# Expert stage: the first block's tokens by a one-hot product from on-chip memory, the row factor on ScalarE, and two expert numbers ahead of the rest

**Profile.** How to read it: one execution, slowest core, us unless ns; L and a number is a source line. 1 busy time by engine, 2 the same in 40 slices (tenths; PEclk the granted TensorE clock), 3 DMA queues, 4 the chain that set the end, 5 groups by cost and what they waited for, 6 DMA issues and landing times.

```text
span 4193.9 us, 60007 instructions
## 1 busy us (share of the span) xinstructions
PE 3988.4 (95%) x24968; PEld 3081.6 (73%) x24968; DVE 2537.5 (61%) x4303; ACT 1954.1 (47%) x3242; POOL 238.7 (6%) x215
## 2 busy tenths in 40 slices
PE   7999899999988899989999989999999999799998
PEld 5755678886867688868777667778787776577786
DVE  4277489985265799954446955444544459655444
ACT  3256378884354688842233434322323334343222
POOL 0033100000021000010000000000000000000000
PEclk9999899999999899999999999999999999999999
DMA  5455199982200999932222101222222231012221
GB/s 233 172 201 202 66 426 408 408 362 106 87 22 6 395 415 409 394 135 81 101 86 91 41 23 44 98 81 96 91 101 90 77 110 46 3 49 93 83 98 66
DMA packets 63720, 638.88 MB, mean 152 GB/s; under 512 B 6695, under 2 KB 6951, under 8 KB 28888
## 3 DMA queue, kind: packets, MB, share of 16 engines
q1 hardware_dynamic: 47896, 578.42, 35.1%
q0 software_dynamic: 8928, 32.51, 2.1%
q10 hardware_dynamic: 6624, 24.12, 1.4%
HBM read 604.57 MB, written 35.69 MB: 153 GB/s over the span
## 4 chain that ended last, share of the span: by engine, by line
PE 83%; DVE 9%; ACT 4%; issue 2%; DMA 1%; POOL 0%; DVEq 0%; POOLq 0%; SPq 0%; ACTq 0%
PE ps L363 14%; PE ps L367 14%; PE ps L368 14%; PE ps L1477 4%; PE ps L1479 4%; PE ps L1478 4%; PE ps L1497 2%; PE ps L1499 2%; PE ps L1498 2%; DVE wbuf_r L344 2%; PE ps L594 1%; PE ps L387 1%; PE ps L1052 1%; PE ps L1034 1%; PE ps L388 1%
## 5 line engine op out<-in xcount | busy, mean ns | idle before, releaser
L367 PE MATMUL ps<-arena_r,wbuf_r 128*128 128x512 f32 x2784 | 1114.2, 400 | 0.0
L344 DVE TENSOR_TENSOR wbuf_r<-slot,wbuf_r 128x512 fp32r<-128x512 f32 (+2 forms) x824 | 588.8, 722 | 700.1 <-ACT wbuf_r L334 691.3
L363 PE MATMUL ps<-hT_r,wbuf_r 128*128 128x512 f32 x2112 | 854.0, 404 | 15.3 <-DVE arena_r L484 10.7
L368 PE MATMUL ps<-hT_r,wbuf_r 128*128 128x512 f32 x2112 | 840.7, 398 | 0.0
L334 ACT ACTIVATE wbuf_r<-slot 128x512 fp32r<-128x512 f32 (+2 forms) x824 | 500.9, 614 | 674.7 <-PE ps L368 598.7
L367 PEld LDWEIGHTS ps<-arena_r,wbuf_r 128*128 128x128 f32 x2784 | 525.6, 189 | 128.4 <-issue 2.6
L363 PEld LDWEIGHTS ps<-hT_r,wbuf_r 128*128 128x128 f32 x2112 | 399.7, 189 | 136.6 <-DVE arena_r L484 18.8
L368 PEld LDWEIGHTS ps<-hT_r,wbuf_r 128*128 128x128 f32 x2112 | 400.2, 190 | 99.7
L363 PE MATMUL ps<-arena_r,wbuf_r 128*128 128x512 f32 x704 | 282.2, 401 | 0.4
L368 PE MATMUL ps<-arena_r,wbuf_r 128*128 128x512 f32 x672 | 266.5, 397 | 0.0
L1372 DVE TENSOR_TENSOR wbuf_r<-arena,wbuf_r 128x1024 fp32r<-128x1024 f32 x164 | 195.7, 1219 | 46.6 <-ACT wbuf_r L1365 46.1
(11 more groups left out here) (564 smaller groups left out, 6874.1 us busy)
## 6 DMA issues: line engine op xcount, KB each, us to landing
arena<-in_moe SPq DMA_DIRECT2D x82, 2048.0 KB, 10.8
slot<-in_moe SPq DMA_DIRECT2D x54, 2048.0 KB, 10.7
slot<-in_gu SPq DMA_DIRECT2D x40, 2048.0 KB, 7.7
slot<-in_ada SPq DMA_DIRECT2D x20, 2048.0 KB, 7.6
slot<-in_down SPq DMA_DIRECT2D x16, 2048.0 KB, 7.8
slot<-in_win SPq DMA_DIRECT2D x12, 2048.0 KB, 7.7
yrow<-arena ACTq DMA_DIRECT2D x46, 512.0 KB, 10.8
slot<-in_hgrn SPq DMA_DIRECT2D x8, 2048.0 KB, 7.9
```

What stands on the lines that cost most here:

```text
L344: v.tensor_tensor(lo[:, 0:w], src[:, off:off + w], hi[:, 0:w].bitcast(F32), ALU.subtract) \
L363: p.matmul(bank, hi[:, cs], rh[:, k, :], start=k == 0, stop=False, skip_group_check=True)
L367: p.matmul(bank, hi[:, cs], rl[:, k, :], start=False, stop=False, skip_group_check=True)
L368: t = p.matmul(bank, lo[:, cs], rh[:, k, :], start=False, stop=k == kt - 1, skip_group_check=True)
```

**Old kernel.**

| quantity | value |
|---|---|
| time, median of 3 runs (lowest to highest) | 4195.17 us (4195.1 to 4196.57) |
| time of the profiled execution, and its span | 4195.72 us, 4193.9 us |
| busy share of the span: PE, PEld, DVE, ACT, POOL | 95%, 73%, 61%, 47%, 6% |
| mean granted clock of TensorE over the span | 0.975 |
| granted clock 490 to 500, 500 to 510, 510 to 520, 520 to 530 us | 0.84, 0.55, 0.79, 0.53 |
| GB/s moved in 500 to 510, 510 to 520, 520 to 530, 530 to 540 us | 162, 299, 416, 429 |
| 560 to 940 us (expert blocks, first layer): PE busy, DVE busy, DMA share, GB/s | 379.76 us of 380, 344.39 us, 0.98, 400 |
| 1420 to 1790 us (second layer): the same | 370.00 us of 370, 335.52 us, 0.98, 402 |
| start of the sums of squares on PE, first and second layer | 486.95, 1347.87 us |
| start of the first expert matmul (line 1477), first and second layer | 523.49, 1384.68 us |

**Computes.**

```python
shift, scale, gate = jnp.split(mod[1], 3, axis=-1)
h = rms_norm(x, norm_g[layer, 1]) * (1.0 + scale[:, None, :]) + shift[:, None, :]
y = hier_moe(h, ...)
x = x + gate[:, None, :] * y

def hier_moe(h, w_router_group, w_router_expert, w1, w3, w2):
    ...
    grp = jnp.argmax(p_group, axis=-1)                       # 4 groups
    ...
    top_p, top_i = lax.top_k(jax.nn.softmax(e_logits, axis=-1), MOE_TOP_K)   # 2 of 4 experts
    expert = grp[:, None] * MOE_EXPERTS_PER_GROUP + top_i
    y = grouped_expert_ffn(tok, expert, weight, w1, w3, w2)

def grouped_expert_ffn(tok, expert, weight, w1, w3, w2):
    # the 1024 (token, expert) pairs sorted by expert, each expert's run padded to blocks of 128: 23 blocks
    ...
    def expert_block(args):
        xblk, e = args
        return (jax.nn.silu(xblk @ w1[e]) * (xblk @ w3[e])) @ w2[e]
    yb = lax.map(expert_block, (xb, blk_e)).reshape(p, d)
    ...
```

**Change tried.** The shift is no longer added by DVE: a matmul of `turned_root` (the identity scaled by the root of the mean square) with the shift's row is added onto the transposed rows in PSUM, and ACT multiplies the sum by the factor. The first block's turned tokens come from a product of the rows in SBUF with a one-hot matrix `hit`, 32 fp32 matmuls of 128x128x128, in place of store, gather and transposes; blocks 1 to 22 are gathered as before. The numbers of the first two blocks' experts are computed right after the ends of the runs, the others and the mixing weights in step 1 of the block loop; the first weight matrix is issued after the two numbers, its second half behind the stores of the rows. The slots' places are computed in units of blocks with fewer instructions. The part of the sums of squares that GpSimd has ready moves ahead of the last tile's logits. Six filling matmuls that waited for the rows become three behind the index product. Allocation of buffers is left out below, as are removed helper lines.

```diff
                     sp.wait_ge(*e)
-                if (b, i) == (0, 2):
+                if (b, i) == (1, 0):
+                    sp.wait_ge(*pe.at(n, "row", 3, 1))
+                if (b, i) == (1, 1):
                     sp.wait_ge(*tokens_out.at(n, "all"))
+                    sp.wait_ge(*pe.at(n, "x turned", 0, 1))
                 src = T["moe"][bass.ds(expert[b] + 16 * m.l, 1), i, :, :].rearrange("a p c -> (a p) c")
 ...
                         js = slice(j * 1024, j * 1024 + 1024)
-                        if j == 2:
-                            sp.wait_ge(*gathered[0].at(n, 0))
                         s.dma_start(dst[:, js], src[:, js]).then_inc(*first_in[j].mark(n))
+                        if j == 1:
+                            for t4 in range(4):
+                                sp.wait_ge(*act.at(n, "row", t4, 1))
+                                s.dma_start(hrow[t4 * 128:t4 * 128 + 128, :], m.rows[:, t4, :]) \
+                                    .then_inc(*tokens_out.mark(n, "all"))
                     return
 ...
             def up(b):
+                if b == 2:
+                    sp.wait_ge(*dve.at(n, "experts"))
                 expert[b] = s.value_load(m.ebi[0:1, b:b + 1], min_val=0, max_val=15)
 ...
             bank = m.first.buf("logits")
+            if k == 7:
+                pe.wait_ge(*pool.at(n, "sum", 6))
+                for t4 in range(4):
+                    p.matmul(bank[:, 80 + t4:81 + t4], m.acc[:, t4 * 128:t4 * 128 + 128], ones[:, 0:1], start=False,
+                             stop=False, skip_group_check=True)
             pe.wait_ge(*act.at(n, "h", k))
 ...
             bank = m.first.buf("logits")
-            for part in range(2):
-                pe.wait_ge(*(act.at(n, "sq", 7) if part else pool.at(n, "sum", 6)))
-                src = m.sq[1] if part else m.acc
-                for t4 in range(4):
-                    t = p.matmul(bank[:, 80 + t4:81 + t4], src[:, t4 * 128:t4 * 128 + 128], ones[:, 0:1], start=False,
-                                 stop=part == 1, skip_group_check=True)
+            pe.wait_ge(*act.at(n, "sq", 7))
+            for t4 in range(4):
+                t = p.matmul(bank[:, 80 + t4:81 + t4], m.sq[1][:, t4 * 128:t4 * 128 + 128], ones[:, 0:1], start=False,
+                             stop=True, skip_group_check=True)
             t.then_inc(*pe.mark(n, "sums"))
 ...
                 for hf in range(2):
-                    bank = m.rps.take((t4, hf), (dve, n, "row", t4, hf))
+                    bank = m.rps.take((t4, hf), (act, n, "row", t4, hf))
                     for e in m.rps.before((t4, hf)):
 ...
                     for k in range(4):
-                        t = p.transpose(bank[:, k * 128:k * 128 + 128], m.h[:, hf * 4 + k, t4 * 128:t4 * 128 + 128], ident)
-                    t.then_inc(*pe.mark(n, "row", t4, hf))
+                        p.matmul(bank[:, k * 128:k * 128 + 128], m.h[:, hf * 4 + k, t4 * 128:t4 * 128 + 128], ident,
+                                 start=k == 0, stop=False, is_transpose=True, skip_group_check=True)
+
+            def shifted(t4):
+                pe.wait_ge(*act.at(n, "turned root", t4))
+                for hf in range(2):
+                    pe.wait_ge(*act.at(n, "shift row", hf))
+                    p.matmul(m.rps.buf((t4, hf)), m.turned_root[:, t4, :], m.shift_row[:, hf * 512:hf * 512 + 512],
+                             start=False, stop=True, skip_group_check=True).then_inc(*pe.mark(n, "row", t4, hf))
             for t4 in range(3):
                 rows(t4)
+            shifted(0)
             bank = m.second.take("ranks", (dve, n, "slots"))
 ...
             t.then_inc(*pe.mark(n, "ranks"))
+            shifted(1)
+            shifted(2)
             rows(3)
-            bank = m.first.take("index", (dve, n, "index"))
-            for e in m.first.before("index"):
+            shifted(3)
+            banks_x = [m.second.take(("x", 0), (dve, n, "x lo", 0, 0)), m.first.take(("x", 1), (dve, n, "x lo", 0, 1))]
+            for e in m.second.before(("x", 0)) + m.first.before(("x", 1)):
+                pe.wait_ge(*e)
+            pe.wait_ge(*dve.at(n, "first block"))
+            for t4 in range(4):
+                for hf in range(2):
+                    pe.wait_ge(*act.at(n, "row", t4, hf))
+                    for k in range(4):
+                        dt = hf * 4 + k
+                        t = p.matmul(banks_x[hf][:, k * 128:k * 128 + 128], m.rows[:, t4, dt * 128:dt * 128 + 128],
+                                     m.hit[:, t4, :], start=t4 == 0 and k == 0, stop=t4 == 3, skip_group_check=True)
+                    if t4 == 3:
+                        t.then_inc(*pe.mark(n, "x turned", 0, hf))
+            bank = m.rps.take("index", (dve, n, "index"))
+            for e in m.rps.before("index"):
                 pe.wait_ge(*e)
 ...
             t.then_inc(*pe.mark(n, "index"))
+            bank = m.rps.take("busy")
+            for e in m.rps.before("busy"):
+                pe.wait_ge(*e)
+            busy_pe(p, bank, 3)
 
 ...
                         pe.wait_ge(*e)
-                    if b == 0 and hf == 0:
-                        pe.wait_ge(*dve.at(n, "row", 3, 1))
-                        busy_pe(p, bank, 6)
                     pe.wait_ge(*gathered[b % 2].at(n, b))
 ...
             for t in range(NB + 2):
-                if t < NB and t != 1:
+                if 1 < t < NB:
                     turn_x(t)
 ...
                 .then_inc(*act.mark(n, "root"))
+            act.chain()
+            for t4 in range(4):
+                a.activation(m.turned_root[:, t4, :], ident, ACT.Copy, scale=m.root[:, t4:t4 + 1]) \
+                    .then_inc(*act.mark(n, "turned root", t4))
             act.wait_ge(*dve.at(n, "group less top"))
 ...
             a.activation(m.w2, m.d, ACT.Exp).then_inc(*act.mark(n, "second exp"))
+            act.wait_ge(*dve.at(n, "factor"))
+            for t4 in range(4):
+                for hf in range(2):
+                    act.wait_ge(*pe.at(n, "row", t4, hf))
+                    a.activation(m.rows[:, t4, hf * 512:hf * 512 + 512], m.rps.buf((t4, hf)), ACT.Copy,
+                                 scale=m.rs[:, t4:t4 + 1]).then_inc(*act.mark(n, "row", t4, hf))
+
+            def turned(b, hf):
+                return ps.buf(("x", b, hf)) if b else (m.first if hf else m.second).buf(("x", hf))
 
 ...
                     act.wait_ge(*pe.at(n, "x turned", b, hf))
-                    a.activation(m.xh[b % 2][:, hf * 512:hf * 512 + 512], ps.buf(("x", b, hf)), ACT.Copy) \
+                    a.activation(m.xh[b % 2][:, hf * 512:hf * 512 + 512], turned(b, hf), ACT.Copy) \
                         .then_inc(*act.mark(n, "x hi", b, hf))
 ...
             ahead = iter([piece for step in m.steps for piece in step])
-            for _ in range(3):
-                moe_hi(a, m, next(ahead))
+            moe_hi(a, m, next(ahead))
             for t in range(NB + 2):
 ...
                     x_hi(0)
+                    for _ in range(2):
+                        moe_hi(a, m, next(ahead))
                 for i in range(len(m.steps[t])):
 ...
             v.tensor_tensor_scan(m.end, ones[:, 0:16], m.nb, 0.0, ALU.mult, ALU.add).then_inc(*dve.mark())
+            iota = cn("iota")
+
+            def experts(b0, b1, key):
+                nb = b1 - b0
+                tt(m.cmpb[:, b0:b1, :], iota[:, b0:b1].unsqueeze(2).to_broadcast([128, nb, 16]),
+                   m.end.unsqueeze(1).to_broadcast([128, nb, 16]), ALU.is_ge)
+                reduce(m.ebf[:, b0:b1], m.cmpb[:, b0:b1, :], ALU.add)
+                ts(m.ebf[:, b0:b1], m.ebf[:, b0:b1], 15.0, None, ALU.min, None)
+                copy(m.ebi[:, b0:b1], m.ebf[:, b0:b1], n, key)
+            experts(0, 2, "first experts")
             tt(m.beg, m.end, m.nb, ALU.subtract)
-
-            def all8(x):
-                return x.rearrange("p j (a e) -> p (j a) e", a=4)
-            iota = cn("iota")
-            tt(m.pk, m.H, bank[:, 0:64].unsqueeze(1).to_broadcast([128, 2, 64]), ALU.mult, n, "slots")
-            reduce(m.rj, all8(m.pk), ALU.add)
-            tt(all8(m.pk), all8(m.H), m.beg.unsqueeze(1).to_broadcast([128, 8, 16]), ALU.mult)
-            reduce(m.bj, all8(m.pk), ALU.add)
-            ts(m.kj, m.rj, 128.0, None, ALU.is_ge, None)
-            stt(m.kj, m.rj, 256.0, m.kj, ALU.is_ge, ALU.add)
-            stt(m.kj, m.rj, 384.0, m.kj, ALU.is_ge, ALU.add)
-            stt(m.lo, m.kj, -128.0, m.rj, ALU.mult, ALU.add)
-            tt(m.hi, m.bj, m.kj, ALU.add)
+            stt(m.place.rearrange("p (a e) -> p a e", a=4), bank[:, 0:64].rearrange("p (a e) -> p a e", a=4), 1.0 / 128,
+                m.beg.unsqueeze(1).to_broadcast([128, 4, 16]), ALU.mult, ALU.add, n, "slots")
+            tt(m.pk, m.H, m.place.unsqueeze(1).to_broadcast([128, 2, 64]), ALU.mult)
+            reduce(m.in_blocks, m.pk.rearrange("p j (a e) -> p (j a) e", a=4), ALU.add)
```

(74 more changed lines are left out.)

**After the run.** Faster: a run takes 0.59% less time than it did.

| kernel | median us (lowest to highest) | runs |
|---|---|---|
| before | 4196.57 (4195.10 to 4204.65) | 5 |
| changed | 4173.72 (4172.67 to 4176.65) | 5 |

The ratio is 0.9941 with a 95% interval of 0.9928 to 0.9955: 22.9 us less by the medians. The profiled execution of the changed kernel took 4175.61 us, its span is 4173.8 us and its mean granted clock 0.979.

What follows compares the result with a forecast made beforehand. The prediction took the kernel to be bound by TensorE. First expert matmul 7.5 us earlier, plus some 4 us less about 1.5 us in block 0, made 10 us per layer, 20 us in all: 4175 us, range 4163 to 4188 us.

Steps and rivals of the forecast that it cites:

- That only the head matters, twice: Change acts only from sums of squares to first expert matmul, about 36.5 us, twice in the run; TensorE sets pace afterwards.
- The first half matrix is issued near 498 us: In the head, the first two expert numbers come early, so the first half matrix is issued 10 us earlier than 508.7.
- The rows end near 502 us, and the product takes 9 to 11 us: In the head on PE, shift pairs end near 502 us; the one-hot product's 64 records end near 512.
- the index product and the three filling matmuls, priced at 3.6 us: End of the head on PE: they add 3.6 us, first expert matmul near 516 instead of 523.5, 7.5 us earlier.
- Block 0 gains another 4 us from full clock and early weights, less 1.5 us for the mixing weights: First expert block: no half clock or late-weight stalls, some 4 us; mixing weights moved onto DVE in step 1 cost 1.5.
- Weights are ahead: First expert block: premise that weights arrive before PE needs them, part of the some 4 us gain there.
- The other side: half clock under the product, 4208 us: Head: half clock doubles some 17 us of new PE work, experts start near 530, about 4208 us; chance of slower 0.04.
- The shift on TensorE: In the head on PE: four shift pairs cost 2 x 0.85 us each at the full clock.

**Why the prediction held, and which terms were off.**

It forecast 4175 us (4163 to 4188); 4173.72 us was measured. The path was right; two terms of its sum were wrong, in opposite directions, and one of them, the gain inside the first expert block, did not exist.

**The main cause.** The first expert block needs its tokens and its weights, and before the change both came late through the same DMA engines: a gather of 6.41 us from DRAM, then 3.98 us for the rest of the first matrix, which had been held back for the gather's sake. Computing two expert numbers first lets the matrix start 10 us earlier, and the one-hot product takes the first block's gather out of its way. Neither part gives the whole. With the early weights put into the kernel before and nothing else, the gather took 11.93 us and the kernel 4204.17 us against 4193.62 us for the kernel before, 10.6 us slower; with the second half of the matrix held back until the gather had landed, the gather took 4.56 us and the loss was gone (4197.87 against 4195.51 us, within the noise). With the whole change but the early weights, the first matrix issued only after the product, the kernel took 4185.22 us against 4195.51 us, 10.3 us faster. Together they gave 22.9 us. So the early weights cost 10.6 us beside the gather and are worth 12.6 us (22.9 less 10.3) beside the product. The 10.3 us also hold the smaller parts of the change (the shorter arithmetic of the slots, the earlier sums of squares, fewer filling matmuls), which no run takes apart. The one-hot matrix was ready at 499.7 us and the product began at 501.5 us, straight behind PE's shift matmuls, so the shorter arithmetic of the slots did not by itself set its start.

**That only the head matters, twice.** Right. Before and after, every block from the second on takes 18.0 us, and the lead won in a head (11.6 us in the first layer, 11.5 us in the second) stays through its stage.

**The first half matrix is issued near 498 us.** Right: 498.46 us.

**The rows end near 502 us, and the product takes 9 to 11 us.** The rows ended where expected, at 501.5 us. The product's price was mis-sized: it was taken from 24 transposes of the kernel before, 0.177 us each, as if that were the full clock's price. The granted clock was 0.51 from 489 to 492 us, in the middle of them; eight such transposes at a clock of 1.00 took 0.88 us from start to start in the changed kernel, 0.11 us each. The product ran at 1.00, and its 64 records took 0.114 us each, 7.31 us in all. That is 2.7 us of the miss; the index product and the three filling matmuls, priced at 3.6 us, took 2.9, and the rest is the rows' 0.5 us and rounding. So the first expert matmul started at 511.70 us, 11.8 us earlier and not 7.5 us.

**Block 0 gains another 4 us from full clock and early weights, less 1.5 us for the mixing weights.** This step failed. From the first expert matmul to the transposes ahead of block 1's `down` it took 38.1 us before and 38.4 us after in the first layer (37.7 and 38.5 us in the second), so nothing was gained there. The clock did improve, from a mean of 0.88 over this stretch to 0.96, but PE's idle time in it rose from 2.7 to 4.8 us: 2.32 us at the last piece of the first matrix, 1.16 us for the rows of block 2, which are still gathered beside the weights, and 1.29 us ahead of block 0's `down`, where before it was 2.67 us. "Weights are ahead" was the wrong premise. The product had moved PE so far ahead that the weights became the limit again: the DMA engines are full from 500 us on (353, then 427 and 428 GB/s), and the second matrix lands at 518.7 us. The 2.32 us themselves stand right behind the mixing weights and the later expert numbers on VectorE (3.1 us), but taking these away wins nothing: with them one place later in VectorE's list the wait moved on to the second matrix and grew to 3.38 us.

**The sum.** 7.5 plus 2.5 gave 10 us per layer; 11.8 minus 0.2 was measured, 11.6 us. The forecast was so close partly by luck: one term was 4.3 us too small and the other 2.7 us too large, and of the 23.1 us won in the two layers some 3 us were lost elsewhere (20.1 us remain between the two profiled spans), for which the sum had no term.

**The other side: half clock under the product, 4208 us.** It did not happen. PE had work without a gap from the transposes on, and the clock from 500 to 510 us was 1.00. The case is real, though: with the shift moved back to VectorE, PE stood idle for 3.68 us ahead of the product, the clock was 0.50 in its first 5 us, and it took 9.77 us.

**The shift on TensorE.** It costs 7.4 us of PE time in the head, and the prediction counted it as a price of the change. With the shift back on VectorE the ratio was 0.9941, as in the changed kernel: what it takes on TensorE it seems to give back in unbroken work and a free VectorE.

**What to carry to other kernels.**

When the first product of a stage waits for two inputs that share the DMA engines, starting one earlier can slow the other by more than it wins (here 10.6 us lost over two layers); take one of them off the DMA path first, then start the other. Rows that are already on chip can be picked by a one-hot product: here 32 fp32 matmuls, 7.31 us, replaced a gather of 6.41 us and eight transposes, and took the store ahead of them off the path. Before removing small work ahead of a late piece, look at what arrives next: if the next transfer lands later anyway, the wait only moves. A price read from a trace holds for the clock of its window: look at the granted clock beside it before using it elsewhere.

**What was not expected of the hardware.**

- The same gather of 128 rows of 4 KB took 4.56 us with no weights in flight, 6.41 us in the kernel before beside half a matrix, and 11.93 us with weights streaming.
- An fp32 matmul of 128x128x128 took 0.228 us (two records of 0.114 us) at the full clock.
- In both kernels the granted clock stood near 0.5 from 489 to 492 us although PE was busy without a gap, with 24 transposes in a row, and was back at 1.00 at 492 us. Eight transposes between other matmuls, at 498.9 us in the changed kernel, had 1.00. Why it fell is not settled.
- An idle time of 2.32 us inside block 0 was followed by records 0.43 us apart instead of 0.23 us, the half clock, where the same engine had been busy without a gap for over 25 us before it. The idle times of 1.16 and 1.29 us that followed had a granted clock of 1.00 behind them.
